# A reordered FFN head, and modulation blocks beside the down units alone

**Profiler page.** One profiled execution on the slowest core, in us unless ns is written; L12 is line 12 of the kernel. 1 busy time (PEld: TensorE's weight loads), 2 busy tenths in 40 slices (PEclk: granted clock), 3 DMA queues, 4 the chain that ended last, 5 costly groups with the idle time before them and its releaser, 6 DMA issues.

```text
span 3493.4 us, 47706 instructions
## 1 busy us (share of the span) xinstructions
PE 3285.5 (94%) x18173; PEld 2726.0 (78%) x18173; DVE 2329.0 (67%) x3810; ACT 1484.6 (42%) x2432; POOL 432.2 (12%) x388
## 2 busy tenths in 40 slices
PE   7998989999999889999998887999998999999998
PEld 5775869999977677888886576999997866678886
DVE  4767378988878647778335747888886555565345
ACT  3436354443444644233335545444444444444233
POOL 2005200000000453000003521000001033200000
PEclk9999989999999999999999999999999999999998
DMA  6440123445222134646220212334531311123332
GB/s 214 130 127 13 45 67 109 127 139 151 78 79 61 31 74 127 193 161 198 62 63 21 43 37 74 103 115 135 160 92 49 70 28 31 37 73 104 90 101 74
DMA packets 452930, 321.90 MB, mean 92 GB/s; under 512 B 55128, under 2 KB 418046, under 8 KB 452704
## 3 DMA queue, kind: packets, MB, share of 16 engines
q1 hardware_dynamic: 442784, 304.14, 29.3%
q0 software_dynamic: 9920, 14.71, 1.7%
HBM read 313.20 MB, written 3.57 MB: 91 GB/s over the span
## 4 chain that ended last, share of the span: by engine, by line
PE 72%; DVE 14%; ACT 5%; issue 5%; DMA 3%; POOL 0%; DVEq 0%; SPq 0%; ACTq 0%; POOLq 0%
PE PS L1384 68%; PE PS L1852 3%; DVE CPROD L3529 2%; DMA MS<-in_mod_turned 2%; DVE TMP L3994 1%; DVE RINGL L3580 1%; ACT BIG L2581 1%; DVE TMP L3623 1%; DVE TMP L3081 1%; DVE ATT L3349 1%; DVE SPL L3013 1%; DVE TMP L3214 0%; ACT SPH L2197 0%; DVE X L3464 0%; DVE HL L3225 0%
## 5 line engine op out<-in xcount | busy, mean ns | idle before, releaser
L1384 PE MATMUL PS<-HH,SPH 128*128 128x512 f32 (+1 forms) x2024 | 722.8, 366 | 35.0 <-ACT HH L2389 11.0
L1384 PE MATMUL PS<-HL,SPH 128*128 128x512 f32 (+1 forms) x2024 | 700.0, 363 | 4.3 <-DVE HL L3225 1.4
L3013 DVE TENSOR_TENSOR SPL<-RAW,SPH 128x1024 fp32r<-128x1024 f32 (+3 forms) x256 | 306.3, 1197 | 312.8 <-ACT SPH L2197 312.6
L1384 PEld LDWEIGHTS PS<-HH,SPH 128*128 128x128 f32 x2024 | 384.1, 190 | 121.7 <-issue 38.9
L1384 PE MATMUL PS<-HH,SPL 128*128 128x512 f32 (+1 forms) x2024 | 464.8, 365 | 0.0
L1384 PEld LDWEIGHTS PS<-HL,SPH 128*128 128x128 f32 x2024 | 380.3, 190 | 64.9 <-DVE HL L3225 5.8
L1384 PEld LDWEIGHTS PS<-HH,SPL 128*128 128x128 f32 x2024 | 353.7, 190 | 66.5 <-issue 7.6
L2197 ACT ACTIVATE SPH<-RAW 128x1024 fp32r<-128x1024 f32 (+3 forms) x256 | 263.9, 1031 | 303.1 <-PE PS L1384 228.9
L3529 DVE CUSTOM_DVE_ANT_0 CPROD<-MS,CB 128x1024 f32<-128x1024 f32 x224 | 273.9, 1223 | 39.7 <-DMA MS<-in_mod_turned 22.2
L3349 DVE TENSOR_REDUCE ATT<-PS 128x1 f32<-128x768 f32 x160 | 146.1, 951 | 120.5 <-PE PS L1384 120.2
L1384 PE MATMUL PS<-HQL,RINGH 128*128 128x384 f32 x640 | 216.4, 338 | 0.0
(11 more groups left out here) (495 smaller groups left out, 6526.0 us busy)
## 6 DMA issues: line engine op xcount, KB each, us to landing
MS<-in_mod_turned SPq DMA_DIRECT2D x144, 512.0 KB, 4.5
RAW<-in_l_w_up SPq DMA_DIRECT2D x48, 512.0 KB, 3.8
RAW<-in_w_in SPq DMA_DIRECT2D x40, 512.0 KB, 4.8
MS<-in_w_mod SPq DMA_DIRECT2D x32, 512.0 KB, 4.7
RAW<-in_l_w_in SPq DMA_DIRECT2D x26, 512.0 KB, 3.8
RAW<-in_w_gate SPq DMA_DIRECT2D x24, 512.0 KB, 4.2
RAW<-in_w_val SPq DMA_DIRECT2D x24, 512.0 KB, 4.0
RAW<-in_w_down SPq DMA_DIRECT2D x16, 704.0 KB, 4.6
```

Of the source, the lines that this page charges most:

```text
L1384: return pe.matmul(o, a, b, start=start, stop=stop, skip_group_check=onto_read)
L3013: dve.tensor_tensor(wlo(t)[:, 0:kc, :], RAW[slot][:, 0:kc, :], whi(t)[:, 0:kc, :].bitcast(F32), ALU.subtract).then_inc(S.lo_ready, 1)
```

**Starting point.**

- median of three runs: 3492.7 us (3492.36 to 3493.56)
- the profiled execution: 3495.23 us, span 3493.4 us
- TensorE (PE) busy: 3285.5 us, 94%
- VectorE (DVE) busy: 2329.0 us, 67%
- ScalarE (ACT) busy: 1484.6 us, 42%
- up and down units of layer 0, of layer 2: about 500 to 945 us, about 2171 to 2610 us
- granted TensorE clock, 478 to 514 us, first head: 0.84
- granted TensorE clock, 2153 to 2188 us, second head: 0.81
- PE waits, 540 to 930 us: 2.5 us in five waits

**Task.**

```python
def adaln(cvec, w, b, n):
    m = jax.nn.silu(cvec) @ w[:, : n * D_MODEL] + b[: n * D_MODEL]
    return jnp.split(m, n, axis=-1)

def conv_ffn(h, P):
    gt = dwconv(h @ P["w_gate"], P["ffn_conv_w"], P["ffn_conv_b"])
    return (jax.nn.silu(gt) * (h @ P["w_val"])) @ P["w_down"]
...
        x_lat = x_lat + g1 * mixer_merge(pa, o, pc, P, lam_init)
        h2 = modulate(rms_norm(x_lat, norm2_g[l]), sh2, sc2)
        x_lat = x_lat + g2 * conv_ffn(h2, P)
```

**Change tried.** Of the 48 modulation blocks none stands beside an up pair any longer; the four groups of down units have 8, 12, 14 and 14 of them instead of 7, 8, 12 and 12, with up to two beside one unit. In the head, `fold_h` runs after the value tile of pair 0 instead of ahead of and inside that pair; the weight split of the fourth tile on ScalarE comes ahead of the first gate; the two first `sum_high` and the first units' weights come between the tap and the silu of pair 1; the two last `sum_high` and `sum_low`, and the high and low parts of pair 1's result, move into the first units, and the silu of the condition to unit 8. In layer 0 the bias of h is added to the kept copy in a step of its own, behind the high part. The first two weight tiles of the tail have buffers of their own, and are loaded and split some units before the end.

```diff
-BLOCKS_BESIDE_UP = {6: 1, 10: 1, 13: 1, 14: 1, 15: 1, 16: 1, 17: 1, 18: 1, 19: 1}
-BLOCKS_BESIDE_DOWN = ((0, 1, 1, 1, 1, 1, 1, 1), (1,) * 8, (2, 1) * 4, (2, 1) * 4)
+BLOCKS_BESIDE_UP = {}
+BLOCKS_BESIDE_DOWN = ((1,) * 8, (2, 1) * 4, (2, 2, 2, 1) * 2, (2, 2, 2, 1) * 2)
...
+        raw_place = lambda t: RAWT[0] if t in tails else RAWT[1] if t - 1 in tails else RAW[t % 2]
...
+        RAWT = [place("RAWT0", [P, FFC - TAIL_F, P], F32, vt0 + 8 * D), place("RAWT1", [P, FFC - TAIL_F, P], F32, wa0)]
...
-                if t in tails or t - 1 in tails:
-                    F = tails[t - j]["fast"]
+                if t in tails:
+                    sp.wait_ge(S.mod_summed, 48 * (layers.index(tails[t]) + 1))
+                if t - 1 in tails:
+                    F = tails[t - 1]["fast"]
+                    sp.wait_ge(S.unit_lo, F.base + F.end_of("f", FFC - 1 if len(F.loads) % 2 else FFC - 2))
+                if t - 2 in tails:
+                    F = tails[t - 2]["fast"]
                     sp.wait_ge(S.unit_lo, F.base + F.n)
...
                     if x.lead and j < 2:
-                        split_next(t + 1)
+                        if not (x.cut and j == 1):
+                            split_next(t + 1)
+                        if x.cut and j == 0:
+                            split_next(t + 2)
...
-                        high(seam.parts[n], shift, c, None if x is layers[0]["w_out"] else TMP[c % 2])
+                        high(seam.parts[n], shift, c, middle_place(x, c))
+                        if x is layers[0]["w_out"] and c:
+                            bias_h(seam.parts[n], n, shift, c - 1)
...
+            def bias_h(part, n, shift, c):
+
+                a, m = part
+                act.wait_ge(S.h_ready, h_before(0, 1) + DC * n + c + 1)
+                act.activation(H32[:, c, a:a + m], H32[:, c, a:a + m], ACT.Identity, bias=shift(cond_of(part), c)).then_inc(S.h_biased, 1)
...
-            def begin_fast(L, j):
-
-                F = L["fast"]
-                if j == 1:
-                    sum_high(F, L, 0)
-                    sum_high(F, L, 1)
-                if j == 2:
-                    for u in range(AHEAD):
-                        unit_high(F, L, u)
-                if j == 3:
-                    sum_high(F, L, 2)
-                    sum_high(F, L, 3)
...
+                high_at[1] = HEAD_F - 1
                 for s, (kind, f, p) in enumerate(F.units):
-                    if s == F.n - 1:
-                        split(td + 1, td + 1, kc_of[td + 1])
...
+                    if s == 0:
+                        sum_high(F, L, 2)
+                    if s == 1:
+                        sum_high(F, L, 3)
                     if s in high_at:
                         mid_high(high_at[s])
+                    if s == 8:
+                        cond_silu(li)
...
-                    if s == F.n - 2:
+                    if s == F.n - 5:
                         split(td, td, kc_of[td])
+                    if s == F.n - 4:
+                        split(td + 1, td + 1, kc_of[td + 1])
...
+                            tapped = w.last
+                            if L["fast"] and f == HEAD_F - 1:
+                                sum_high(L["fast"], L, 0)
+                                sum_high(L["fast"], L, 1)
+                                for u in range(2):
+                                    unit_high(L["fast"], L, u)
                             act.wait_ge(S.ffn_conv, w.seen(S.ffn_conv))
-                            act.wait_ge(*w.last)
+                            act.wait_ge(*tapped)
                             act.activation(TMP[0][:, 0:T], TMP[0][:, 0:T], ACT.Silu)\
                                 .then_inc(S.ffn_silu, w.one(S.ffn_silu))
...
                 F = L["fast"]
-                if j == 2:
-                    for k in range(4):
-                        sum_weights(F, L, HEAD_F, k)
+                if j == 1:
+                    for n in range(4):
+                        fold_h(F, n)
+                if j == 2 * HEAD_F - 2:
                     unit_low(F, 0)
                     unit_low(F, 1)
+                    sum_weights(F, L, HEAD_F, 0)
+                    sum_weights(F, L, HEAD_F, 1)
                     sum_low(F, 0)
                     unit_low(F, 2)
+                    sum_weights(F, L, HEAD_F, 2)
                     unit_low(F, 3)
                     sum_low(F, 1)
-                if j == 3:
-                    sum_low(F, 2)
-                    sum_low(F, 3)
+                    sum_weights(F, L, HEAD_F, 3)
...
+                    if s < 2:
+                        sum_low(F, 2 + s)
...
-                if L["fast"]:
-                    fold_h(L["fast"], 0)
...
-                        if L["fast"] and j == 0:
-                            fold_h(L["fast"], 1)
-                            fold_h(L["fast"], 2)
-                        if L["fast"] and j == 1:
-                            fold_h(L["fast"], 3)
                         gate_or_val(j, t, s)
```

More of the change, by code:

```diff
@@ L255, in build @@
     for t in range(n_tiles):
-        if t in ahead_tiles or t in third_tiles or t - 3 in heads or t in tails:
+        if t in ahead_tiles or t in third_tiles or t - (2 * HEAD_F - 1) in heads or t in tails:
             weight_slot.append(2)
@@ L539, in build @@
             down_added = sem("down_added")
+            h_biased = sem("h_biased")
             h_summed = sem("h_summed")
@@ L577, in fast_pair @@
         def fast_pair(F, L, f):
-            pair = (f - HEAD_F) % 2
+            pair = f % 2
             first = L["ffn"][0][0].t0 % 2
@@ L1093, in load @@
                 for c, m in pieces:
-                    sp.dma_start(RAW[slot][:, 0:x.kc, at:at + m], rows[:, :, c:c + m]).then_inc(S.slab_landed[slot], 16)
+                    sp.dma_start(raw_place(t)[:, 0:x.kc, at:at + m], rows[:, :, c:c + m]).then_inc(S.slab_landed[slot], 16)
                     at += m
@@ L1125, in load_block @@
                     sp.wait_ge(S.mod_done, 48)
-                    sp.wait_ge(S.tile_done, layers[li]["ffn"][0][0].t0 + 4)
+                    sp.wait_ge(S.tile_done, layers[li]["ffn"][0][0].t0 + 2 * HEAD_F)
                 if 48 * li + m >= 2:
@@ L1141, in load_weights @@
                 elif second or n:
-                    sp.wait_ge(S.lo_ready, layers[li]["ffn"][0][0].t0 + 4)
+                    sp.wait_ge(S.lo_ready, layers[li]["ffn"][0][0].t0 + 2 * HEAD_F)
                 if kind == "f":
@@ L1548, in fast_ffn @@
                 for half in range(2):
-                    freed[t0 % 2, half] = (S.tile_free, t0 + 2)
-                    freed[1 - t0 % 2, half] = (S.tile_free, t0 + 4)
+                    freed[t0 % 2, half] = (S.tile_free, t0 + 2 * HEAD_F - 2)
+                    freed[1 - t0 % 2, half] = (S.tile_free, t0 + 2 * HEAD_F)
                     freed[3, half] = (S.tile_free, t0 + 3)
@@ L2196, in split @@
                         act.wait_ge(S.unit_done, L["fast"].base + L["fast"].n)
-                act.activation(whi(t)[:, 0:kc, :], RAW[slot][:, 0:kc, :], ACT.Copy).then_inc(S.hi_ready, 1)
+                act.activation(whi(t)[:, 0:kc, :], raw_place(t)[:, 0:kc, :], ACT.Copy).then_inc(S.hi_ready, 1)
             def split_next(t):
@@ L2334, in rms_seam @@
                                 root(later)
+                    if x is layers[0]["w_out"]:
+                        bias_h(seam.parts[n], n, shift, DC - 1)
                 parts_freed[0] += len(seam.parts) - 1
             parts_freed = [0]
+            def bias_h(part, n, shift, c):
+                a, m = part
+                act.wait_ge(S.h_ready, h_before(0, 1) + DC * n + c + 1)
+                act.activation(H32[:, c, a:a + m], H32[:, c, a:a + m], ACT.Identity, bias=shift(cond_of(part), c)).then_inc(S.h_biased, 1)
             def high(part, shift, c, place_):
@@ L2343, in high @@
                 act.wait_ge(*w.last)
-                if place_ is None:
-                    act.activation(H32[:, c, a:a + m], H32[:, c, a:a + m], ACT.Identity, bias=shift(cond_of(part), c)).then_inc(S.act_step, w.one(S.act_step))
-                    act.wait_ge(*w.last)
-                    act.activation(HH[:, c, a:a + m], H32[:, c, a:a + m], ACT.Copy).then_inc(S.h_hi, w.one(S.h_hi))
-                    return
                 act.activation(HH[:, c, a:a + m], place_[:, a:a + m], ACT.Identity, bias=shift(cond_of(part), c)).then_inc(S.h_hi, w.one(S.h_hi))
@@ L2389, in make_h_normed, with cond_silu @@
                     act.activation(HH[:, c, 0:T], h[:, 0:T], ACT.Copy).then_inc(S.h_hi, w.one(S.h_hi))
+            def cond_silu(li):
+                act.wait_ge(S.cond_landed, 32 * (li + 1))
+                act.activation(CB[:, :, :], CB[:, :, :], ACT.Silu).then_inc(S.cond_ready, w.one(S.cond_ready))
             def sum_high(F, L, n):
@@ L2394, in sum_high @@
                 if n >= 2:
-                    act.wait_ge(S.tile_done, L["ffn"][0][0].t0 + 4)
```

(45 more changed lines are left out.)

**After the run.** New time over old: 1.005, so close to no change.

The changed kernel takes 3511.83 us (median of 4 runs, 3510.5 to 3518.49) beside 3493.13 us of the kernel before: a ratio of 1.005, 95% interval 1.0031 to 1.0069. It is slower by 18.7 us, which the range forecast, 3475 to 3502 us, does not hold. The profiled execution took 3510.5 us, with a span of 3508.7 us, 15.3 us more than the span before.

The account below looks back on a forecast made before the run. TensorE sets the pace in both 768-token FFNs, standing still where VectorE or ScalarE is late. Terms -15 - 3 - 2 + 19 give about -1 us; with 3 us more for the clock, 3489 us, range 3475 to 3502 us.

Parts of the forecast that it names:

- about 20 us gained elsewhere: Both 768-token FFNs: 15 us from two heads, 3 us from early tail loads, about 2 us from up pairs freed of blocks.
- what it allowed for the clock: In the heads: 3 us more gain allowed for the clock; the granted clock over the head before was 0.84.
- the plan's term: Down-unit groups: moved blocks cost about 4 us behind the group of 12, 2.6 us behind each of 14; about 9.5 us per FFN.
- the size of the heads: Heads of both FFNs: unit 3 comes about 7.5 us earlier, not 12 us; two heads give 15 us.
- no slack: Behind both groups getting 14 blocks: TensorE already waits 0.24 and 0.50 us for low weights, so 2.6 us more work stalls each.
- the strongest way to the other side: Three blocks in a row wait on two buffers; four groups lose 4 us more each, about 3505 us; chance of slower 0.24.
- tails whose first two tiles are loaded early: Start of the tail in both FFNs: early loads give at most 1.4 us each, 3 us together.
- up pairs without blocks: Up pairs of the FFNs: freed of modulation blocks, they give about 2 us.

**Why the prediction was wrong.**

**The main cause.** Forecast were 3489 us, 4 us less than before; measured are 3511.83 us, 18.7 us more. The kernel is slower because the new plan puts 12, 14 and 14 modulation blocks beside the second, third and fourth group of down units. Put alone into the kernel before, the plan costs 30.8 us (3526.35 us beside 3495.6 us); with the plan of before, the changed kernel takes 3483.09 us, 12.5 us less than the kernel before. The forecast had about 19 us for the plan and about 20 us gained elsewhere, 23 us with what it allowed for the clock; measured are about 31 and 12.5 us. The step that failed first is the plan's term, 9.5 us in each FFN: it counted VectorE's added work less its slack, and put later landings of blocks and the clock behind the new waits at nothing. From group 1 to the tail the plan costs 15.8 us in layer 0 and 18.1 us in layer 2 (402.2 instead of 386.4 us, and 403.4 instead of 385.3 us, with head and tail as changed). (The term's own parts, 4 us and twice 2.6 us, add up to 9.2, not 9.5 us.) The second step that failed is the size of the heads.

**The place was right, the cause in part.** The prediction said that VectorE has no slack behind the two groups that get 14 blocks and about 1 us behind the group that gets 12, and that the loss would stand there. TensorE now waits 3.2 to 5.3 us there in one piece, six times (and 1.2 to 1.6 us for low weights behind the groups of 12), where single waits before were under 1 us. With only 128 of 1024 columns summed in each block, these waits all but vanish and the time is 3470.15 us. But with a quarter of each block loaded, and VectorE's work whole, no wait is left behind the groups of 14: there VectorE's work alone had room for the two more blocks. The small waits of before (0.24 and 0.50 us), which the prediction read as no slack, already had 5.3 and 5.7 us of VectorE's waits for landing blocks ahead of them.

**The waits were sized too low, mainly by the landings.** The forecast took extra work less slack, 4 us behind the group of 12 blocks and 2.6 us behind each of 14. Measured, from the waits in the changed kernel's trace: 5.2 and 4.9 us behind the groups of 12, and 3.2 to 5.3 us behind those of 14 (and once 0.53 us more). In layer 0, VectorE waited 8.2 and 7.5 us for blocks in the groups of 14, where it had waited 5.3 and 5.7 us before; with up to two blocks beside a unit the two buffers cover the landings less than they did. Such waits for the two buffers were named as the strongest way to the other side, with 4 us in each of four groups, but the sum had nothing for them; they came, in smaller size. With a quarter of each block loaded, 3.7 us behind the group of 12 stayed, where eight blocks take two products each: that part is VectorE's work alone, and close to the 4 us forecast for it.

**The clock behind each wait was left out.** This is the larger miss. From group 1 to the tail the plan costs 33.9 us in the two FFNs together, by the stretches just named. TensorE's waits in these stretches sum to 27.0 us with the new plan and 4.2 us with the old one, so they explain 22.8 us, some 4 us more than the 19 forecast, and 11.1 us are left, for which the forecast had nothing; from group 2 to the tail TensorE is busy 5.8 and 5.6 us longer in the two layers (297.56 instead of 291.72 us, and 296.80 instead of 291.19 us), for the same matmuls. (The two profiled executions as a whole differ by only 27.4 us, since the stages outside the two FFNs, where the kernels do the same, took 6.6 us longer with the old plan; why is not known.) The trace shows where the busy time comes from: from 673 to 690 us, after waits of 1.55 and 3.69 us, the granted clock is 0.80 of full speed; within it, from 682.89 to 688.30 us, it is 0.50, so TensorE ran at 1.2 instead of 2.4 GHz there, and from group 2 to the tail it is 0.98 with the new plan and 1.00 with the old. The stretch between groups 2 and 3 grew by 8.3 us for 5.2 us of waits. The Trainium skill ("TensorE: Matmul & The Clock Gate", section "What's actually happening") says that the clock gate follows how busy TensorE has recently been; the trace agrees with its 0.80 behind the waits. The prediction had the clock only in the heads, 3 us on the side of the gain, and none behind its own new waits. Nor did that gain show: TensorE is busy for 84.4 us in the head of layer 0 instead of 84.2 us, and for 92.5 instead of 91.2 us in that of layer 2.

**The path was named wrongly.** The prediction followed the low weights from VectorE to TensorE. The long waits end otherwise: ScalarE's copy of the first product stands in its list behind two weight copies, which wait for VectorE's weight sums; behind the group of 12 blocks in layer 0 ScalarE had stood idle for 12.13 us for the first of the two. The Trainium skill ("PSUM — Partial Sum Buffer", section "Engine vs sequencer instructions") calls the lists of ScalarE and VectorE strictly first in, first out; the trace agrees, since the copy ran only at 682.28 us, behind both, though the unit whose product it copies had ended at about 675.3 us. Whether an earlier place for that copy would help was not tried. By this trace little was to be had, since the low weights that VectorE makes for the next units came late too: those of the fourth unit behind the group were ready only at 686.5 us.

**The heads.** The prediction placed unit 3 (the fourth up unit) 7.5 us earlier in each of the two heads. Measured from the row sums of the norm ahead of the FFN, the first matmul of unit 3 comes 8.3 us earlier in layer 0 (53.3 instead of 61.6 us) and 9.0 us earlier in layer 2 (62.4 instead of 71.3 us): this step was right. But up to the first group of down units only 6.0 and 3.2 us of it are left, and the prediction had carried the 7.5 us through. In layer 0 a new wait of 1.48 us stands behind the silu of the condition, 1.90 us on ScalarE from 524.30 us on, which the change had moved from the end of the head to beside unit 8. In layer 2 the same wait is 3.00 us instead of 1.20 us, since there ScalarE also scales the residual beside these units, before as after, and from unit 3 to the first group the granted clock is 0.90 instead of 0.99. So 9.1 us, not 15, came of the heads.

**The tails and the up pairs.** The forecast gave 3 us for tails whose first two tiles are loaded early, and 2 us for up pairs without blocks. The tail's wait of 1.43 us went in both FFNs. With the old plan kept, group 4 to the tail is 2.4 and 2.9 us shorter, 5.3 us together: more than forecast, in part since smaller waits ahead of the tail went too. What the freed up pairs gave is not seen by itself; from group 1 to 2, where no wait was left, it is about 0.4 us in each layer.

**What to carry to other kernels.**

Price moved work by the engine's slack in the stretch where it lands, and count the waits for its buffers there too: here two blocks beside one unit, with two buffers, made VectorE wait about 8 us for blocks in one group, about 2 to 3 us more than before. To each new wait of TensorE add what the clock takes behind it; here 22.8 us of waits cost 33.9 us. Where two parts of a change can be separated by two constants, forecast and measure them apart, since they may have opposite signs: here the reordered head and tail gained 12.5 us, and the block plan lost 31 us.

**What was not expected of the hardware.**

One wait of 3.7 us of TensorE in a stretch without others lowered the granted clock enough to cost about half as much again: with a quarter of each block loaded, the stretch between groups 2 and 3 of layer 0 is 5.8 us longer than before, for one wait of 3.70 us, and the clock is 0.65 over the 4.9 us behind it. The second head shows that the same waits need not cost the same. The timelines have waits of 0.8, 2.8, 3.6 and 3.0 us among its units in the changed kernel, with the old plan put back, with only 128 columns of each block summed, and with a quarter of each block loaded. But the head took 107.5 and 107.4 us in the first two and 104.5 us in the others, with granted clocks over its first 26 us of units of 0.87 and 0.93. Why the clock differed is open.
